# Loads for the next stage issued inside the stage before, in a five-stage decoder kernel

## The diff under test

Four things are moved or re-ordered.

- The first two units of `w_in` for the joined stage are loaded by SyncE, rounded by ScalarE and split by GpSimd in the compression stage; the tiles get fixed places that both stages know. The wait of SyncE for the two last stores of the compression moves to the joined stage, ahead of the load that reads them.
- In the joined stage VectorE evicts four chunks, not one, before it splits the keys, and the compressed keys are loaded third, not first.
- SyncE's stream in the joined stage loads, after the recurrence has ended, the page table, `km`, `vm`, the first two `q` tiles, and later the first six slots of the ring (four page loops of eight pages, two window loads). They go into memory of tiles that are no longer in use.
- In the sampling stage VectorE, not GpSimd, splits the input of the projection; its filler starts at step 8, and one later point is dealt 2 ticks, not 4; the second weight unit is rounded and split ten steps later. SyncE issues the loads of that input before it clears semaphores.

```diff
@@ compress
         def _(pool):
             pages(pool, 2, CUTS[2], CUTS[3])
+            for u in range(2):
+                pool.wait_ge(next_hi, u + 1)
+                pool.tensor_tensor(first["lo"][:, u], first["raw"][:, u], first["hi"][:, u].bitcast(F32),
+                                   ALU.subtract).then_inc(next_lo, 1)
...
             pages(sp, 0, 8, CUTS[1])
+            sp.wait_ge(cp_in, 64)
+            for u in range(2):
+                sp.dma_start(first["raw"][:, u], d["w_in"][FIRST_UNITS[u]]).then_inc(next_in, 16)
...
-            sp.wait_ge(c_out, 32)
             sp.wait_ge(f_out, 16 * 8)
...
                 s = n % 2
+                if n < 2:
+                    act.wait_ge(next_in, 32)
+                    act.activation(first["hi"][:, n], first["raw"][:, n], ACT.Copy).then_inc(next_hi, 1)
                 act.wait_ge(mm_done, n + 1)
...
             output(3)
+            pe.wait_ge(next_lo, 2)
@@ attention_and_recurrence
+    AHEAD = END + 1
...
+            def memory_ahead():
+                sp.wait_ge(sc_done, 2 * NBLK)
+                sp.wait_ge(gm_done, 9 * NBLK)
+                sp.dma_start(then["pt"][:], d["page_table"]).then_inc(per["soft"][SOFT_PT], 16)
+                sp.dma_start(then["km"][:], d["memn"].rearrange("h p n -> p h n")).then_inc(per["soft"][SOFT_MEM], 16)
+                sp.dma_start(then["vm"][:], d["memv"].rearrange("h t p n -> p h t n")).then_inc(per["soft"][SOFT_MEM], 16)
+                for m in range(2):
+                    sp.dma_start(then["q"][:, m], d["zn"][6:10][:, :, m * P:(m + 1) * P].rearrange("h p n -> p h n")).then_inc(
+                        per["soft"][SOFT_Q + m], 16)
+
+            def ring_ahead(i):
+                slot, landed = then["ring"][:, i], per["soft"][SOFT_RING + i]
+                if i == 0:
+                    sp.wait_ge(y_out, 32 * NBLK)
+                    sp.wait_ge(per["soft"][SOFT_PT], 16)
+                b = 2 * (i // 3) + i % 3
+                if i % 3 == 2:
+                    for x in range(2):
+                        sp.dma_start(slot[:, x * WIN:(x + 1) * WIN], d["winkT"][b - 2 + x]).then_inc(landed, 16)
+                else:
+                    with sp.Fori(0, PAGES) as x:
+                        page = sp.value_load(then["pt"][0:1, bass.ds(x + b * PAGES, 1)], min_val=0,
+                                             max_val=d["sel_kT"].shape[0] - 1)
+                        sp.dma_start(slot.rearrange("p (a n) -> p a n", n=P)[:, bass.ds(x, 1), :].rearrange("p a n -> p (a n)"),
+                                     d["sel_kT"][bass.ds(page, 1)].rearrange("a p n -> p (a n)")).then_inc(landed, 16)
...
-            w_load(0)
-            w_load(1)
             q_load(0, 0)
             keys = (d["zn"][0][:, 0:NP_], d["zn"][1][:, 0:NP_], d["kcT"][:, NS * NCK:])
-            for x in (2, 0, 1):
+            for x in range(3):
                 src = keys[x]
+                if x == 2:
+                    sp.wait_ge(per["soft"][29], 32)
...
                 for n in range(NBLK):
                     recurrence(n, J - W[n], J - SIG[n])
+                if J == AHEAD:
+                    memory_ahead()
+                if 0 <= J - AHEAD - 4 < RING:
+                    ring_ahead(J - AHEAD - 4)
...
-            w_low(0)
-            w_low(1)
             q_low(0, 0)
...
-            w_high(0)
-            w_high(1)
             q_high(0, 0)
...
-            evict(0)
+            for g in range(4):
+                evict(g)
             for x, keys in enumerate((k_sel, k_win, k_cmp)):
                 dve.wait_ge(k_hi, x + 1)
                 dve.tensor_tensor(keys[HD:], k_raw[x][HD:], keys[HD:].bitcast(F32), ALU.subtract).then_inc(k_lo, 1)
-            for g in range(1, 3 * NU):
+            for g in range(4, 3 * NU):
@@ memory_and_samples
-    DEAL = {"mat": 1, "ks": 2, "grp": 4, "km": 1, "turn": 2, "vs": 3, "vm": 1}
+    DEAL = {"mat": 1, "ks": 2, "grp": 2, "km": 1, "turn": 2, "vs": 3, "vm": 1}
...
-        n = 0 if p[0] == "mat" and p[1] < 10 else DEAL[p[0]]
+        n = 0 if p[0] == "mat" and p[1] < 8 else DEAL[p[0]]
...
-            sp.dma_start(km[:], d["memn"].rearrange("h p n -> p h n")).then_inc(m_in, 16)
-            sp.dma_start(q[:, 0], tile_of(d["zn"][6:10], 0)).then_inc(q_in[0], 16)
-            sp.dma_start(vm[:], d["memv"].rearrange("h t p n -> p h t n")).then_inc(m_in, 16)
-            sp.dma_start(pt[:], d["page_table"]).then_inc(pt_in, 16)
-            sp.dma_start(q[:, 1], tile_of(d["zn"][6:10], 1)).then_inc(q_in[1], 16)
-            sp.wait_ge(m_in, 32)
             for k in range(KT):
                 sp.dma_start(z[:, k], d["o_lru"][k]).then_inc(x_in[k], 16)
-            constants(0)
-            for i in range(0, NR, 2):
-                ring_load(sp, i)
-            for b in range(1, NS):
+            clear_last(sp)
+            for b in range(NS):
                 constants(b)
...
         def _(pool):
-            pool.wait_ge(m_in, 32)
-            ring_load(pool, 1)
-            for k in range(KT):
-                pool.wait_ge(xu_hi, k + 1)
-                pool.tensor_tensor(x_lo[:, k], z[:, k], x_hi[:, k].bitcast(F32), ALU.subtract).then_inc(xu_lo, 1)
-            for i in range(3, len(ITEMS), 2):
+            for i in range(NR + 1, len(ITEMS), 2):
                 ring_load(pool, i)
...
-                if j in (1, 2):
-                    w_high(j - 1)
+                if j in (1, KT + 3):
+                    w_high(int(j > 1))
...
+            def x_low(k):
+                dve.wait_ge(xu_hi, k + 1)
+                dve.tensor_tensor(x_lo[:, k], z[:, k], x_hi[:, k].bitcast(F32), ALU.subtract).then_inc(xu_lo, 1)
...
-                if j in (3, 4):
-                    w_low(j - 3)
+                if j in (2, KT + 4):
+                    w_low(int(j > 2))
+                if 3 <= j < KT + 3:
+                    x_low(j - 3)
```

More of the change, by code:

```diff
@@ L41 @@
 NHN = 10
+RING = 6
+SOFT_RING, SOFT_MEM, SOFT_Q, SOFT_PT = 4, 10, 11, 13
+FIRST_UNITS = (U_LX, U_LX + 1)
 FRONT_UNITS = (0, 1, 2, 3, 4, 5, 6, 7, 8, 9, 10, 11, 12, 13)
@@ L532, in _, with compress @@
                     head_norm(n - 1)
-def compress(nc, d, per, ahead):
+def compress(nc, d, per, ahead, first):
     rel, hot, w1, nm, pt = (ahead[x] for x in ("rel", "hot", "w1", "nm", "pt"))
@@ L541, in compress @@
         sb, ps, sem = sb_of(nc, ctx, "cmp"), ps_of(nc, ctx, "cmp"), sem_of(nc, ctx, "cmp")
+        zr = sb("zr", [P, 2, 2, 8 * NCK])
         f = sb("f", [P, 4, RLEN])
+        sb("first_end", [P, 512])
         pool_x = sb("pool_x", [P, NS * PAGES, 256])
         zc = sb("zc", [P, 2, NP_])
-        zr = sb("zr", [P, 2, 2, 8 * NCK])
         cp = sb("cp", [P, 2, 2, 8, NCK])
@@ L561, in compress @@
         w_in = sem("w_in")
+        next_in, next_hi, next_lo = sem("next_in"), sem("next_hi"), sem("next_lo")
         bias_mm, bias_ev, f_out = sem("bias_mm"), sem("bias_ev"), sem("f_out")
@@ L564, in compress @@
                                                                  sem("act_done"), sem("o_mm"), sem("o_ev"), sem("z_done"),
-                                                                 sem("c_out"))
+                                                                 per["soft"][29])
         sq_done, ms_mm, rt_done, rc_done, kc_done = sem("sq_done"), sem("ms_mm"), sem("rt_done"), sem("rc_done"), sem("kc_done")
@@ L755, in _, with attention_and_recurrence @@
             output(3)
-def attention_and_recurrence(nc, d, per, h_hi, h_lo):
+            pe.wait_ge(next_lo, 2)
+def attention_and_recurrence(nc, d, per, h_hi, h_lo, first, then):
     NJ, NH, NB, CWD, NBLK = 12, 6, 2 * QT, 4, 4
@@ L769, in attention_and_recurrence @@
     NU = len(UNITS)
+    assert tuple(UNITS[:2]) == FIRST_UNITS
     PRE = 24
@@ L830, in attention_and_recurrence @@
     LAST = max(NST + 2, END)
+    AHEAD = END + 1
+    assert AHEAD + RING + 8 < NST
     with ExitStack() as ctx:
@@ L836, in attention_and_recurrence @@
         k_cmp = sb("k_cmp", [P, G, NCK], F32R)
+        cmask = sb("cmask", [P, NCMP])
+        nmx = sb("nmx", [P, 2])
+        sb("units", [P, 3, 2, KT, P])
+        raw, w_hi, w_lo = first["raw"], first["hi"], first["lo"]
         v_sel = sb("v_sel", [P, QT, P])
@@ L842, in attention_and_recurrence @@
         cstrip = sb("cstrip", [P, G, R, CU - 40])
-        cmask = sb("cmask", [P, NCMP])
         q = sb("q", [P, 2, 2, G, P], F32R)
@@ L847, in attention_and_recurrence @@
         gsl = sb("gsl", [P, 2, G, 3])
-        nmx = sb("nmx", [P, 2])
         rs = sb("rs", [P, 2])
@@ L852, in attention_and_recurrence @@
         oT = sb("oT", [P, 2, P])
-        raw = sb("raw", [P, 2, KT, P])
-        w_hi = sb("w_hi", [P, 2, KT, P], F32R)
-        w_lo = sb("w_lo", [P, 2, KT, P], F32R)
         zf = sb("zf", [P, 4, CW])
@@ L922, in w_load @@
             def w_load(u):
-                if u >= 2:
-                    sp.wait_ge(f_lo, u - 1)
+                if u >= 4:
+                    sp.wait_ge(f_lo, u - 3)
```

(76 more changed lines are left out.)

## The computation

```python
def prompt_layer(x, mem, table, p):
    lru_x, lru_gate, q, cmp_kv, sel_kv, win_kv, ngate, mq, merge = project(x, p)   # rmsnorm(x) @ w_in
    o_lru, conv_new, h_new = lru_branch(lru_x, lru_gate, ...)                      # convolution, gates, linear recurrence
    kc = rmsnorm(compress(cmp_kv[:, :, 0], p['pe_cmp_k'], p['w_cmp_k1'], p['w_cmp_k2']), p['g_nsa_k'][0])
    vc = compress(cmp_kv[:, :, 1], p['pe_cmp_v'], p['w_cmp_v1'], p['w_cmp_v2'])
...
    o_nsa = lax.map(block, ...)         # nsa_attend: compressed, selected and window keys, gated sum
    mkv = mem_kv_proj(mem, p)
    o_mem = mem_attend(mq, mkv)         # softmax(mq @ mk) @ mv over 256 memory rows
    y = merge_ffn(x, o_lru, o_nsa, o_mem, merge, p)
...
def sample_layer(x, cmp_pool, sel_pool, page_table, win_buf, mem_kv, h0, conv0, table, p):
...
    sel_all = jnp.concatenate([gather_past(sel_pool), sel_kv], axis=1)   # pool[page_table]: 8 pages of 128 rows a sample
    win_all = jnp.concatenate([win_buf, win_kv], axis=1)
    o_nsa = nsa_attend(q, qpos, kc, vc, ks, vs, win_all[:, :, 0], win_all[:, :, 1], wpos, ngate, table)
    o_mem = mem_attend(mq, mem_kv)
    y = merge_ffn(x, o_lru, o_nsa, o_mem, merge, p)
...
def merge_ffn(x, o_lru, o_nsa, o_mem, merge, p):
    z = (merge[:, :, 0] * (o_lru @ p['w_up_a']) + merge[:, :, 1] * (o_nsa @ p['w_up_b'])
         + merge[:, :, 2] * (o_mem @ p['w_up_m']))
```

## Baseline

| | |
|---|---|
| time, median of 3 runs | 2421.78 us (2420.06 to 2423.03) |
| profiled execution: own time, span | 2421.03 us, 2419.4 us |
| PE busy | 2289.9 us (95%) |
| DVE, ACT, POOL busy | 1316.7, 791.6, 785.7 us |
| granted clock, mean | 0.969 of 2.4 GHz |
| joined stage's 344-column matmuls with `att_w_lo` | 201.5 us, 624 of them, mean 323 ns |

### Its profile

One profiled execution on the slowest core, in us unless ns is written; L12 is line 12 of the kernel. 1 busy time (PEld: TensorE's weight loads), 2 busy tenths in 40 slices (PEclk: granted clock), 3 DMA queues, 4 the chain that ended last, 5 costly groups with the idle time before them and its releaser, 6 DMA issues. The chain is left out here.

```text
span 2419.4 us, 39116 instructions
## 1 busy us (share of the span) xinstructions
PE 2289.9 (95%) x14855; PEld 2105.2 (87%) x14855; DVE 1316.7 (54%) x2376; ACT 791.6 (33%) x1527; POOL 785.7 (32%) x563
## 2 busy tenths in 40 slices
PE   7998897999999999989967899999999999999999
PEld 7998647989999888888956576999999999999999
DVE  6467112636536577466546121773576666666666
ACT  5223011234244364454434100433332322232222
POOL 2212201212212110011013121234566666666665
PEclk9999598999999999999989999999999999999999
DMA  4332607325624312111045343542111111111112
GB/s 166 128 105 97 209 5 206 84 88 187 157 61 121 73 56 82 46 57 50 27 137 131 115 132 102 204 162 99 62 39 50 53 53 54 53 53 44 53 45 106
DMA packets 135433, 226.96 MB, mean 94 GB/s; under 512 B 30842, under 2 KB 93178, under 8 KB 134652
## 3 DMA queue, kind: packets, MB, share of 16 engines
q1 hardware_dynamic: 117596, 190.98, 26.0%
q0 software_dynamic: 5664, 21.79, 2.7%
q10 hardware_dynamic: 12000, 11.80, 1.7%
HBM read 176.80 MB, written 55.08 MB: 96 GB/s over the span
## 5 line engine op out<-in xcount | busy, mean ns | idle before, releaser
L1040 POOL TENSOR_TENSOR att_w_lo<-att_raw,att_w_hi 128x1024 fp32r<-128x1024 f32 x40 | 99.7, 2493 | 525.1 <-ACT att_w_hi L1183 525.1
L1188 ACT ACTIVATE att_pr<-att_S,att_nmx 128x63 f32<-128x63 f32 (+8 forms) x192 | 109.9, 572 | 387.6 <-DVE att_nmx L1373 383.5
L1150 PE MATMUL att_facc<-h_hi,att_w_hi 128*128 128x344 f32 x624 | 209.4, 336 | 18.5 <-POOL att_w_lo L1040 13.2
L1150 PE MATMUL att_facc<-h_hi,att_w_lo 128*128 128x344 f32 x624 | 201.5, 323 | 0.0
L1150 PE MATMUL att_facc<-h_lo,att_w_hi 128*128 128x344 f32 x624 | 201.4, 323 | 0.0
L2574 POOL TENSOR_TENSOR up_w_lo<-up_raw,up_w_hi 128x512 fp32r<-128x512 f32 x112 | 158.1, 1424 | 35.3 <-ACT up_w_hi L2424 34.0
L2960 DVE TENSOR_TENSOR up_z<-tl_bank,up_z 128x688 f32<-128x688 f32 x176 | 153.9, 875 | 24.0 <-PE tl_bank L2813 4.4
L1150 PEld LDWEIGHTS att_facc<-h_hi,att_w_hi 128*128 128x128 f32 x624 | 119.9, 192 | 20.0 <-POOL att_w_lo L1040 13.4
L2761 PE MATMUL tl_bank<-up_x_hi,up_w_lo 128*128 128x258 f32 x640 | 129.0, 283 | 0.0
L2761 PE MATMUL tl_bank<-up_x_lo,up_w_hi 128*128 128x258 f32 x640 | 128.9, 283 | 0.0
L2761 PE MATMUL tl_bank<-up_x_hi,up_w_hi 128*128 128x258 f32 x640 | 128.5, 282 | 0.0
(11 more groups left out here) (455 smaller groups left out, 6321.9 us busy)
## 6 DMA issues: line engine op xcount, KB each, us to landing
up_raw<-in_w_ff SPq DMA_DIRECT2D x66, 512.0 KB, 3.6
z<-att_zf SPq DMA_DIRECT2D x120, 172.0 KB, 4.2
att_raw<-in_w_in SPq DMA_DIRECT2D x40, 512.0 KB, 4.2
tl_tmp<-z SPq DMA_DIRECT2D x24, 516.0 KB, 6.2
fr_raw<-in_w_in SPq DMA_DIRECT2D x14, 512.0 KB, 5.2
zn<-fr_x SPq DMA_DIRECT2D x10, 516.0 KB, 3.0
fr_x<-in_xT SPq DMA_DIRECT2D x8, 644.0 KB, 10.7
up_raw<-in_w_up ACTq DMA_DIRECT2D x10, 512.0 KB, 3.7
```

The costliest lines, as they stand in the source:

```text
L1040: pool.tensor_tensor(w_lo[:, u % 2], raw[:, u % 2], w_hi[:, u % 2].bitcast(F32), ALU.subtract).then_inc(f_lo, 1)
L1150: mm = pe.matmul(sum_place(g), w[:, u % 2, k, :], h[:, k, c * CW:(c + 1) * CW], start=(x == 0), stop=(x == 23))
L1188: act.activation(pr[:, J % 2, 0:n], S[J % 2][:, 0:n], ACT.Exp, bias=nmx[:, J % 2:J % 2 + 1], accum_out=rs[:, J % 2:J % 2 + 1]).then_inc(s_ ...
```

## Measured

Faster: a run takes 0.64% less time than it did.

The changed kernel takes 2407.51 us (median of 8 runs, 2405.57 to 2416.62) against 2423.18 us for the kernel before on the same chips: ratio 0.9936, 95% interval 0.9925 to 0.9947, some 15.5 us faster. The profiled execution of it took 2411.62 us; that of before took 2421.03 us, so the two traces differ by 9.4 us only, less than the medians do.

The account below looks back on a forecast made before the run. Two hand-overs, compression to joined stage and joined to sampling stage, were taken to bound the kernel, TensorE waiting for loads begun after the switch. 12.5 + 9.5 + 1 - 1 = 22 us, from 2421.8 to 2400 us, range 2387 to 2412.

Parts of the forecast that it names:

- the first hand-over: Switch from compression to joined stage: TensorE's wait for the first weights' split shrinks; 12 to 13 us won in sum.
- the 4.1 us stall behind the first eviction: Start of the joined stage: evicting four chunks before the key splits removes this later stall of 4.1 us.
- the step that failed: Joined stage after the early projection: keys, bias strips and values may not be there; 3 us taken back.
- The second hand-over: Switch from joined to sampling stage: only store landing and switch remain, some 3.5 us; about 9.5 us go.
- The split on VectorE: Sampling stage: input splits move to VectorE; 1 us won, counted together with two filler steps starting earlier.
- the earlier filler: Sampling stage: two filler steps start earlier; 1 us won, counted together with the input splits on VectorE.
- The page loops: Joined stage, SyncE queue: four loops of 11.4 us ahead of query loads that have slack; 1 us of stalls on average.
- the worst case: Joined stage: query loads and stores have no slack, attention stalls nearly all 46 us, 2446 us; chance of slower 0.04.

Follow-up runs that it names:

- the first hand-over alone: Against the kernel before, only joined-stage units split in compression and four evictions before the key splits; sampling stage and its loads as before: 2416.02 us, ratio 0.9966.

## Afterwards

### Why the direction was right and the size too large

The forecast was 2400 us, 22 us faster, in a range of 2387 to 2412; 2407.5 was measured, 15.5 us faster. The main cause is the one foreseen: loads and splits that used to begin after a stage switch now begin before it. TensorE's wait fell from 13.2 to 2.1 us at the switch into the joined stage and from 13.3 to 3.3 at the switch into the sampling stage. With only the units for the joined stage prepared in compression the kernel gained about 8 us (ratio 0.9966); with only the sampling stage prepared ahead, and its input split on VectorE, about 10 us (0.9959). Below, the lead is how much earlier the same matmul starts in the trace of the changed kernel than in that of the kernel before.

**The wait at the first hand-over.** I said that 9.5 us of waiting, 2 us of slow clock and the 4.1 us stall behind the first eviction go. TensorE's wait fell by 11.1 us (the switch itself, for which I had left 3 to 4 us, takes 2.1), the slow start from 5 to 3 us, and the stall is gone. Right: near the end of the early projection the lead was 19.6 us, of which 1.2 are an offset of the trace from before the switch.

**What is given back at the start of the attention: the step that failed.** "Keys, bias strips and values, still loaded after the switch, may not be there; I take 3 us back." The place was right, the size was not. TensorE waited 5.2 us for the last of the loads and 1.5 us more, and then ran at half clock to 402 us; the lead fell from 19.6 to 9.7 us, so 10 us went back, not 3. The waits alone are 6.8 us of it, over twice what I had set; the slow clock behind them, some 3 us, I had not priced at all. With 1.5 MB of those loads left out, the 5.2 us wait and the slow stretch disappeared and the kernel ran at a ratio of 0.9908, some 7 us faster than the changed kernel (the intervals just touch). So these loads set this start: from 366 to 395 us the core moved 7.5 MB.

**The second hand-over.** I counted 9.5 us. From the last attention matmul to the first of the sampling stage 13.6 us passed before and 3.6 after: 10 us won.

**The split on VectorE.** I counted 1 us for this and the earlier filler; it was 8. With the input split put back on GpSimd, and the second weight unit split as early as before, the kernel lost about 8 us of its gain (ratio 0.9968); the earlier filler, kept there, won little. GpSimd's splits had held VectorE's work up: a 1.2 us split took 7.9 us beside three of them. The Trainium skill says as much ("SBUF — State Buffer", section "Who interferes with whom"): the port pair that VectorE and GpSimd share is an exclusive lock, and a VectorE instruction with two SBUF inputs contends with a GpSimd instruction that reads SBUF. The trace agrees, and here the loser, with 7.9 us, was held over three instructions in a row.

**The page loops.** I expected 1 us of stalls, and as the worst case all 46 us. SyncE's queue was held for 23 us twice; a query load came late, ScalarE waited 2.9 us and TensorE 2.1, TensorE's clock fell to half for 7 us, and the lead fell by 5.6 us. So more than half of the cost is clock. With the loads spread out, one every four steps, no query load was late and the lead did not fall here. That kernel stood at 0.9917, too close to the changed kernel's 0.9936 for the times to tell the two apart.

**What the sum left out.** In every kernel with the loads ahead the wait for pages while the samples' scores run was 10.1 to 11.2 us, against 7.7 us in the kernel before and 7.5 with the first hand-over alone; about 3 us of lead were lost there, and why was not tried. A later wait, behind VectorE's step on `sam_lc`, is 2.8 us in those kernels and 0.9 in the other two.

In the joined stage, between the first attention output and the late query load, the lead fell from 9.7 to 6.2 us although TensorE's waits there are the same in both traces, 24.2 and 24.1 us. The granted clock is not: the stretch in which most of it was lost, first before and then after the change (engine busy us and counts, PEclk, DMA):

```profile
1100.00:1125.00 25.00, 21.61 (x155) 20.16 (x154) 18.90 (x45) 13.38 (x33) 3.63 (x2) 1.00 0.28 86
```

```profile
1091.00:1119.00 28.00, 24.71 (x154) 23.04 (x152) 19.01 (x44) 13.37 (x33) 3.65 (x3) 0.88 0.25 77
```

With the first hand-over alone the lead falls by 3 us at this place, too, so the loads ahead are not needed for it; why the clock fell in one kernel and not in the other stays open.

In the tail, which the change does not touch, the changed kernel's trace loses 4.6 us more. One place takes most of it. Here a split of GpSimd and an addition of VectorE began within 0.02 us, the addition was the one held up, and TensorE waited; GpSimd, VectorE and TensorE after the change:

```profile
1605.60 2.40 POOL L2587 TENSOR_TENSOR up_x_lo<-up_z,up_x_hi 128x1032 fp32r<-128x1032 f32 x1 [0.99 <-ACT up_x_hi L2393]
...
1605.62 3.47 DVE L2875 TENSOR_TENSOR up_z<-up_z,tl_tmp 128x1032 f32<-128x1032 f32 x1
...
1610.33 1.13 PE L2715 MATMUL tl_bank<-up_x_hi,up_w_hi 128*128 128x344 f32 x3 [2.84 <-issue]
```

In the kernel before, the same pair began as close together, and GpSimd's split was held up:

```profile
1618.83 3.49 POOL L2555 TENSOR_TENSOR up_x_lo<-up_z,up_x_hi 128x1032 fp32r<-128x1032 f32 x1 [1.00 <-ACT up_x_hi L2361]
...
1618.85 1.22 DVE L2843 TENSOR_TENSOR up_z<-up_z,tl_tmp 128x1032 f32<-128x1032 f32 x1
...
1621.31 0.71 PE L2683 MATMUL tl_bank<-up_x_hi,up_w_hi 128*128 128x344 f32 x3 [0.61 <-issue]
```

Three traces with the long addition (3.45 to 3.47 us) show a TensorE wait of 2.8 to 3.2 us at this place, four with the short one (1.22 us) at most 0.9. That this pair causes the wait was read from the traces and not tried, and so was the thought that it is part of the spread of the changed kernel's runs, 2405.6 to 2416.6 us.

**The sum against the trace.** Without the offset of 1.2 us the first hand-over brought 8.5 us where 12.5 were forecast, the second 10.1 for 9.5, the split with the earlier filler 8.0 for 1, and the page loops took 5.6 for 1. Losses of 3.5 us in the joined stage, 4.7 in the rest of the sampling stage and 4.6 in the tail stood in no term. With the offset this makes the 9.4 us by which the two traces differ; the medians differ by 15.5, and why the profiled run was slower than most is not known. It is partly luck that the total came inside the range: the split, counted 7 us too low, made up for much of what the other terms left out.

### What to carry to other kernels

At a stage switch, begin the next stage's first loads and splits before it, and then look at once for what the early start runs into: here 7.5 MB of other loads took back half of what the first hand-over had gained. Price a new wait of TensorE with the slow clock behind it, which here cost 3 us behind 6.8 us of waiting and 3.3 us behind 2.1. A loop of issues holds its queue, here for 23 us twice, and delays the loads behind it: spread it by the deadline of those loads, and keep long GpSimd instructions away from VectorE's critical ones.

### What the runs showed of the hardware

- VectorE and GpSimd: a VectorE instruction can be held up for several GpSimd instructions, not one (7.9 us beside three that lasted 7.0 us; 1.2 us alone). Of two that begin within 0.02 us either may lose: the addition took 3.47 us in one trace and 1.22 us in another, where GpSimd's split took 3.49 us instead of 2.40. The recorded start had GpSimd ahead both times, so it doesn't tell which.
- TensorE's clock: around waits of 5.2 and 1.5 us it was at half, 1.2 GHz, in the stretch from 395 to 402 us. Behind the late query tile and a wait of 2.1 us it was at half again from 1187 to 1194, though the engine was busy in all of these 7 us.
- A loop of eight page loads on SyncE, each with a page number read from memory, holds its queue for 10.8 to 11.4 us, in the joined stage after the change as in the sampling stage before it (11.4).
